# Eight late modulation pieces moved from TensorE to VectorE, with two staging buffers

**Profile.** The page is one execution under the profiler, slowest core; times in us unless marked ns, Lnnn a source line. Parts: engine busy times, 40 slices in busy tenths (PEclk is TensorE's granted clock), DMA queues, the critical chain, the costliest instruction groups (busy, mean ns, idle before and its releaser), DMA issues.

```text
span 1825.5 us, 22633 instructions
## 1 busy us (share of the span) xinstructions
PE 1760.1 (96%) x9017; PEld 1447.4 (79%) x9017; DVE 939.9 (51%) x895; ACT 646.0 (35%) x801; POOL 661.9 (36%) x163
## 2 busy tenths in 40 slices
PE   5999999899999999999999999999999999999997
PEld 2677797688888788888888988888888788888885
DVE  4657657777665555554232346672223555554233
ACT  4332563344455433333333332232222433333221
POOL 2232233333222444443444444434444344443442
PEclk9999999899999999999999999999999999999998
DMA  8563112122111222322222332222222222232221
GB/s 335 208 237 108 47 64 74 51 86 74 47 70 47 88 96 92 103 103 70 96 95 87 115 115 92 92 92 92 92 92 92 83 102 92 97 110 71 95 95 62
DMA packets 29660, 180.79 MB, mean 99 GB/s; under 512 B 4342, under 2 KB 4476, under 8 KB 12060
## 3 DMA queue, kind: packets, MB, share of 16 engines
q1 hardware_dynamic: 24480, 161.50, 25.2%
q10 hardware_dynamic: 5116, 18.39, 2.8%
HBM read 177.78 MB, written 2.10 MB: 99 GB/s over the span
## 4 chain that ended last, share of the span: by engine, by line
issue 65%; PE 19%; POOL 15%; POOLq 0%; DVE 0%; ACT 0%; DVEq 0%; ACTq 0%
POOL wl L499 15%; PE ps L897 6%; PE ps L896 6%; PE ps L895 6%; DVE y L1441 0%; POOLq L504 0%; PE ps L1027 0%; POOLq L498 0%; ACT L600 0%; PE ps L1020 0%; DVE sq L1429 0%; DVEq L171 0%; ACT sq L572 0%; POOL glr L487 0%; ACTq L171 0%
## 5 line engine op out<-in xcount | busy, mean ns | idle before, releaser
L499 POOL TENSOR_TENSOR wl<-raw,wh 128x2048 fp32r<-128x2048 f32 (+1 forms) x152 | 659.9, 4342 | 1136.5 <-ACT wh L543 1136.5
L895 PE MATMUL ps<-xh,wh 128*128 128x512 f32 x1280 | 503.8, 394 | 12.9 <-DVE xl L1404 5.6
L896 PE MATMUL ps<-xl,wh 128*128 128x512 f32 x1280 | 499.4, 390 | 0.0
L897 PE MATMUL ps<-xh,wl 128*128 128x512 f32 x1280 | 499.4, 390 | 0.0
L543 ACT ACTIVATE wh<-raw 128x2048 fp32r<-128x2048 f32 x152 | 291.1, 1915 | 495.3 <-PE ps L897 457.7
L895 PEld LDWEIGHTS ps<-xh,wh 128*128 128x128 f32 x1280 | 240.9, 188 | 75.9 <-issue 24.3
L897 PEld LDWEIGHTS ps<-xh,wl 128*128 128x128 f32 x1280 | 240.8, 188 | 51.0
L896 PEld LDWEIGHTS ps<-xl,wh 128*128 128x128 f32 x1280 | 241.1, 188 | 48.9
L1802 DVE TENSOR_TENSOR fl<-tmp,fh 128x512 f32 x44 | 194.9, 4431 | 84.7 <-ACT fh L799 84.7
L927 PE MATMUL ps<-wh,xh 128*128 128x256 f32 x576 | 169.0, 293 | 1.5 <-POOL wl L499 1.5
L928 PE MATMUL ps<-wh,xl 128*128 128x256 f32 x576 | 163.6, 284 | 0.0
(11 more groups left out here) (241 smaller groups left out, 2160.5 us busy)
## 6 DMA issues: line engine op xcount, KB each, us to landing
raw<-ffn_in_stream SPq DMA_DIRECT2D x44, 1024.0 KB, 4.8
raw<-mixer_stream SPq DMA_DIRECT2D x40, 1024.0 KB, 4.8
raw<-layer_stream SPq DMA_DIRECT2D x36, 1024.0 KB, 4.9
raw<-ffn_out_stream SPq DMA_DIRECT2D x32, 704.0 KB, 4.1
ada_w<-w_ada SPq DMA_DIRECT2D x8, 1024.0 KB, 18.6
ada_late<-w_ada ACTq DMA_DIRECT2D x16, 512.0 KB, 5.2
ada_late<-w_ada ACTq DMA_DIRECT2D x8, 1024.0 KB, 6.9
x<-x_t SPq DMA_DIRECT2D x1, 2048.0 KB, 7.5
```

Of the source, the lines that this page charges most:

```text
L499: nc.gpsimd.tensor_tensor(wl[u][:, 0:size], raw[u][:, 0:size], wh[u][:, 0:size].bitcast(F32), ALU.subtract).then_inc(w_ready, 1)
L895: nc.tensor.matmul(bank_ap, w0, x0, start=first, stop=False)
L896: nc.tensor.matmul(bank_ap, w0, x1, start=False, stop=False)
L897: return nc.tensor.matmul(bank_ap, w1, x0, start=False, stop=last)
```

**Starting point.**

| | before |
|---|---|
| median of 3 runs (lowest, highest) | 1829.73 us (1824.44 to 1832.11) |
| the profiled execution's own time, its span | 1827.28 us, 1825.5 us |
| TensorE busy | 1760.1 us (96%) |
| VectorE, ScalarE, GpSimd busy | 939.9 us, 646.0 us, 661.9 us |
| from 60 to 110 us: TensorE, VectorE, ScalarE busy | 50.0 us, 29.2 us, 19.9 us |
| late loads | 16 of 512 KB and 8 of 1024 KB |

**Computes.**

```python
c_act = jax.nn.silu(c)
for l in range(DEPTH):                                  # 2 layers
    mod = c_act @ w_ada[l] + b_ada[l]                   # w_ada[l]: 1024 x 3072
    shift, scale, gate = jnp.split(mod, 3, axis=-1)
    h = rms_norm(x, norm_g[l]) * (1.0 + scale[:, None]) + shift[:, None]
    proj = h @ w_in[l]
    ...
    x = x + gate[:, None] * y
```

**Modification.** VectorE multiplies each of pieces 0 to 7 by its column of c and adds them in an SBUF tile of 128 x 2048; TensorE then sums that tile over its rows once, with a matrix of ones, after part 19. Pieces 8 to 15 stay with TensorE. There are two staging buffers instead of three (the third one's place holds the sum), a piece is loaded one ahead instead of two, and for the first half the load waits for VectorE's sum in place of TensorE's product. The first copy moves from piece 7 to after part 19, and the first turn from part 17 to part 20.

```diff
--- before.py
+++ after.py
@@ -71,7 +71,7 @@
 
 LATE_SETS = (((0, 2 * D, 2 * D + D), (1, 0, D)), ((1, D, 3 * D),))
 ADA_LATE = len(LATE_SETS) * KT
-LATE_BUFS = 3
+LATE_BUFS = 2
 ADA_COLS = 4
 
 
@@ -134,9 +134,11 @@
         for piece in range(ADA_LATE):
             if n == 4 + piece * 8 // 5:
                 order.append(("ada", piece))
-                if piece % KT == KT - 1:
-                    order.append(("ada_rows", piece // KT))
-        order += [("ada_turn", half) for half in range(2) if n == (17, 30)[half]]
+                if piece == ADA_LATE - 1:
+                    order.append(("ada_rows", 1))
+        if n == 19:
+            order += [("ada_sum",), ("ada_rows", 0)]
+        order += [("ada_turn", half) for half in range(2) if n == (20, 30)[half]]
         order += after.get(n, [])
     return order
 
@@ -282,7 +284,8 @@
         wr = at("wr", [P, KT, P], F32R, at_p)
         o_gla = at("o_gla", [P, TB, WIDTH], F32, at_conv + 4 * S * 4)
         o = (o_gla, o_diff)
-        ada_late = [at(f"ada_late{n}", [P, 2 * D], F32, (at_zg, at_zg + 8 * D, at_v)[n]) for n in range(LATE_BUFS)]
+        ada_late = [at(f"ada_late{n}", [P, 2 * D], F32, (at_zg, at_v)[n]) for n in range(LATE_BUFS)]
+        late_acc = at("late_acc", [P, 2 * D], F32, at_zg + 8 * D)
         mix_h = [at(f"mix_h{g}", [P, HEADS, S], F32R, (arena, at_conv + KT * S * 4)[g]) for g in range(2)]
         mix_l = [at(f"mix_l{g}", [P, HEADS, S], F32R, (arena + HEADS * S * 4, at_conv + 12 * S * 4)[g]) for g in range(2)]
 
@@ -333,6 +336,8 @@
         ada_landed = [sem(f"ada_landed{k}") for k in range(KT)]
         late_landed = [sem(f"late_landed{n}") for n in range(LATE_BUFS)]
         late_used = sem("late_used")
+        late_summed = sem("late_summed")
+        late_sum = sem("late_sum")
         consts = sem("consts")
         dve_step = sem("dve_step")
         act_step = sem("act_step")
@@ -553,7 +558,8 @@
                     return
                 k, buf, at_ = n % KT, n % LATE_BUFS, 0
                 if n >= LATE_BUFS:
-                    act.wait_ge(late_used, n - LATE_BUFS + 1)
+                    old = n - LATE_BUFS
+                    act.wait_ge(*((late_summed, old + 1) if old < KT else (late_used, old - KT + 1)))
                 for la, c0, c1 in LATE_SETS[n // KT]:
                     act.dma_start(ada_late[buf][:, at_:at_ + c1 - c0], ins["w_ada"][la, k, :, c0:c1]
                                   ).then_inc(late_landed[buf], 16)
@@ -693,17 +699,16 @@
                         act.wait_ge(glr_done, l + 1)
                         nc.scalar.activation(glr[0:2 * RANK], ps[0:2 * RANK, 4], ACT.Copy).then_inc(glr_copied, 1)
                         if l == 0:
-                            for n in range(2):
-                                late_load(n)
+                            late_load(0)
                     elif stage == "ada":
                         if l == 0:
-                            late_load(at_[0] + 2)
+                            late_load(at_[0] + 1)
                     elif stage == "ada_rows":
                         if l == 0:
-                            act.wait_ge(late_used, (at_[0] + 1) * KT)
+                            act.wait_ge((late_sum, late_used)[at_[0]], (1, KT)[at_[0]])
                             if at_[0]:
                                 act.wait_ge(late_cols, at_[0])
-                            nc.scalar.activation(sumsq[:], ps[:, 2], ACT.Copy).then_inc(late_rows, 1)
+                            nc.scalar.activation(sumsq[:], ps[:, 3 - at_[0]], ACT.Copy).then_inc(late_rows, 1)
                     elif stage == "conv_act":
                         for m in at_[0]:
                             act.wait_ge(conv_done, l * KT + m + 1)
@@ -999,10 +1004,10 @@
             def late_tile(n):
 
                 k, buf, half = n % KT, n % LATE_BUFS, n // KT
+                if half == 0:
+                    return
                 loads = [len(LATE_SETS[i // KT]) for i in range(n + 1) if i % LATE_BUFS == buf]
                 pe.wait_ge(late_landed[buf], 16 * sum(loads))
-                if k == 0 and half:
-                    pe.wait_ge(late_rows, half)
                 for b in range(ADA_COLS):
                     last = nc.tensor.matmul(ps[32 * b:32 * b + 32, 2], c_wide[:, k],
                                             ada_late[buf][:, b * S:b * S + S],
@@ -1166,6 +1171,13 @@
                     elif stage == "ada":
                         if l == 0:
                             late_tile(at_[0])
+                    elif stage == "ada_sum":
+                        if l == 0:
+                            pe.wait_ge(late_summed, KT)
+                            for b in range(ADA_COLS):
+                                last = nc.tensor.matmul(ps[32 * b:32 * b + 32, 3], ones[:, 0:32],
+                                                        late_acc[:, b * S:b * S + S], start=True, stop=True)
+                            last.then_inc(late_sum, 1)
                     elif stage == "ada_turn":
                         if l == 0:
                             pe.wait_ge(late_rows, at_[0] + 1)
@@ -1650,7 +1662,19 @@
                                                    op0=ALU.mult, op1=ALU.subtract).then_inc(mix_low, 1)
 
                 for stage, *at_ in ORDER:
-                    if stage == "ada_turn":
+                    if stage == "ada":
+                        n = at_[0]
+                        if l == 0 and n < KT:
+                            dve.wait_ge(late_landed[n % LATE_BUFS], 32 * (n // LATE_BUFS + 1))
+                            w = ada_late[n % LATE_BUFS][:]
+                            if n == 0:
+                                ins_ = nc.vector.tensor_scalar(late_acc[:], w, c_act[:, 0:1], None, ALU.mult)
+                            else:
+                                dve.wait_ge(late_summed, n)
+                                ins_ = nc.vector.scalar_tensor_tensor(out=late_acc[:], in0=w, scalar=c_act[:, n:n + 1],
+                                                                      in1=late_acc[:], op0=ALU.mult, op1=ALU.add)
+                            ins_.then_inc(late_summed, 1)
+                    elif stage == "ada_turn":
                         if l == 0:
                             dve.wait_ge(late_cols, at_[0] + 1)
                             if at_[0] == 0:
```

**Estimate beforehand.** The prediction took TensorE to set the pace where the change acts, busy without a gap from 60 to 110 us. From 1829.7 us it took 9.4 saved and added 11 of stalls: about 1832 us, range 1820 to 1845.

**Outcome.** New time over old: 1.0041, so close to no change.

The changed kernel took 1838.41 us (median of 18 runs, 1832.76 to 1841.63) beside 1830.66 us (1824.44 to 1834.74) for the kernel before: a ratio of 1.0041, 95% interval 1.0031 to 1.0051, so some 7.7 us slower. The prediction's 1832 us is 6.4 us too low; its range of 1820 to 1845 us holds the time, and the ratio lies in the band within 0.5%, to which it gave the best chance, though clear of 1.

The account below looks back on a forecast made before the run.

Parts of the forecast that it names:

- the band within 0.5%: Outcome for the whole kernel: time within 0.5% of the kernel before, given chance 0.58.
- TensorE's saving: On TensorE, eight pieces (8.6 us) and a 1.9 us load wait go, a 1.1 us sum comes: at most 9.4 us won.
- VectorE's sums, 2.5 us each: On VectorE, eight accumulations over 2048 columns, estimated at 2.5 us each, 20 us in all.
- three convolution taps: On VectorE beside a GpSimd split of 5.03 us, three taps took 6.55 us instead of 2.33.
- Where the load is late: ScalarE stands some 5 us near 73 us, starts piece 8's load late, and TensorE waits for it after part 16.
- 11 us in the likeliest case: Stalls from late loads and loading one ahead together: 6 to 18 us, 11 likeliest.
- strongest way to slower: VectorE falls behind, piece 8 lands over 10 us after TensorE asks, stalls reach 23 us, kernel ends near 1843 us.
- The second half, 2 to 4 us for loading one ahead: With two buffers, second-half pieces are loaded one ahead, not two, which may cost 2 to 4 us more.
- just fits, but not where it falls: VectorE, busy 29 of the 50 us from 60 to 110, has room for 20 us of sums, but works in order.

**Why the prediction was right or wrong.**

**The main cause.** The kernel got slower, 1838.41 us beside 1830.66 us, because TensorE's saving was spent in one wait of 10.03 us for the load of the first piece that it still multiplies itself, piece 8. With two staging buffers that load goes into the buffer of piece 6, so it may leave only when VectorE has summed piece 6, at about 105.5 us, while TensorE was free for it at 100.4 us and the load needs 4.9 us more. With the sums left whole and only their loads arranged anew (four buffers, other places of issue) the kernel took 1827.20 us beside 1831.13 us for the kernel before, ratio 0.9973 (0.9957 to 0.9990), where the changed kernel stood at 1.0041 (1.0031 to 1.0051). So buffers and places of issue together are worth about 12 us, more than the whole loss; a third buffer with loads two ahead, tried alone, brought 6.4 us of it (ratio 1.0006).

**TensorE's saving, 9.4 us: right in its parts, but 1.6 us leaked away early.** The prediction counted 10.5 us for eight pieces and the first one's wait, less 1.1 us for the one sum over rows. Counted from a common early point, TensorE is free for piece 8 8.9 us earlier than in the kernel before, not 10.5: it waited 1.8 us in all for banks that ScalarE, held up at loads, had not emptied. With the loads arranged anew it was 10.8 us. The one sum over rows costs 1.2 us.

**VectorE's sums, 2.5 us each: right.** They take 2.35 us, the first one 1.29, together 17.7 us against the 20 predicted. That three convolution taps take 6.55 us beside a GpSimd split instead of 2.33 held as well: 6.52 us in the changed kernel. The Trainium skill, in "SBUF — State Buffer", section "Who interferes with whom", has it that a VectorE instruction with two SBUF inputs contends with a GpSimd one that reads SBUF, and that the order of issue decides which of them is blocked. The trace agrees: with the sums cut to 64 columns, one of 0.28 us that began 0.6 us after a split took 4.05 us and ended 0.1 us after that split.

**Where the load is late: the place was right, the size too small.** The prediction had ScalarE stand some 5 us near 73 us, piece 8's load late, and TensorE waiting after part 16. ScalarE stood 9.32 us up to 84.86 us and another 8.62 us up to 101.3 us, and TensorE waited at that place. The stalls of "11 us in the likeliest case" (the sum with them gives 1831.3 us, put as 1832) are the term that was mis-sized: 17 us by the measured times (9.4 us saved, 7.7 us lost). The traces show 15.6 us of them up to piece 15: 1.6 us for banks, 10.0 us at piece 8, 2.2 us of slower clock behind it, 1.8 us later on. The clock is a step that the sum did not have at all: in the wait the granted clock fell to 0.50 and 2.2 us more went before it rose. The prediction's strongest way to slower, a wait of over 10 us at piece 8, is what happened; only the 1843 us that it put with it were too many. That its range of 1820 to 1845 us held the time owes something to its width.

**The second half, 2 to 4 us for loading one ahead: put somewhat high.** In the changed kernel the second half shows but one such wait beyond piece 8, 1.34 us. The kernel before with two buffers alone took 1832.02 us beside 1829.32 us (1.0013, 1.0000 to 1.0026), 2.7 us, but there all sixteen pieces were TensorE's and loaded one ahead.

**VectorE's work "just fits, but not where it falls": half the story.** From 73 to 117 us VectorE was busy 43.0 of 44 us, so there the work filled it. But with the sums cut to 64 columns, some 14 us less work for VectorE, the kernel still took 1832.73 us (1.0011, 0.9998 to 1.0025) and TensorE still waited 7.63 us at piece 8. And with buffers of their own for pieces 8 to 15, and pieces 8 and 9 loaded early, the wait at piece 8 was gone, but TensorE waited 3.3 and 3.2 us for banks instead and the kernel took 1831.76 us (1.0011, 0.9992 to 1.0030). Neither VectorE's work alone nor that one buffer makes the delay, but three in-order queues that wait for each other in turn: a sum for its load, a load for a sum, and behind both ScalarE's copies and bank emptying.

**What stays open.** Of the 12 us, a third buffer and loads two ahead bring 6.4; how the rest divides between the fourth buffer and the places of issue was not tried. About 1.6 us of the difference of the two profiled executions arise near 192 us of the changed one, where its granted clock is at 0.50 for a while and the one before is at 1.00. Five of the eight traces lose 1.5 to 2.7 us at that place, the kernel before with two buffers alone among them, and three lose nothing, the one with the loads arranged anew among them; with one trace of each kernel, why stays open, and whether it belongs to the kernel or to the execution.

**What to carry to other kernels.**

Work moved off the bottleneck engine saves what it cost there only if nothing that engine waits for comes to hang on the new worker: follow each load's release back through the queues, and look at the first item that stays with the bottleneck. A staging depth that was enough while the bottleneck itself emptied the buffers has to be set anew when an engine with a queue of other work does. Cut the moved work to almost nothing in a trial: if most of the wait stays, as 7.63 of 10.03 us did here, it is the coupling more than the work.

**What the runs showed of the hardware that was not expected.**

A wait of TensorE can cost more than its length: after waits of 10.03, 7.63, 5.03 and 4.16 us alike, piece 8 took 1.93 to 1.94 us instead of 1.06, and pieces 8 and 9 lay 9.5 us apart (9.47 to 9.51) instead of 7.36, at a granted clock of 0.50 at first. After a wait of 3.21 us piece 8 took 1.46 us and the two lay 8.44 us apart. The granted clock also fell with TensorE recorded busy throughout: in the changed kernel it was 0.81 from 190 to 192 us and 0.50 from 192 to 194 us, in and behind eight transposes that follow 32 matmuls of 2 columns, with no idle time before. The kernel before ran the same sequence at 1.00.
